# Padded diagonal scores, kept rows of x, early w_out slabs and moved bf16 copies in a decoder layer on eight cores

**Profiler page.** One profiled execution on the slowest core, in us unless ns is written; L12 is line 12 of the kernel. 1 busy time (PEld: TensorE's weight loads), 2 busy tenths in 40 slices (PEclk: granted clock), 3 DMA queues, 4 the chain that ended last, 5 costly groups with the idle time before them and its releaser, 6 DMA issues.

```text
span 3705.9 us, 54129 instructions; the slowest of 8 cores (3692.1 to 3705.9 us)
## 1 busy us (share of the span) xinstructions
PE 3611.3 (97%) x20872; PEld 1896.8 (51%) x20872; DVE 1427.8 (39%) x2165; ACT 1047.3 (28%) x1493; POOL 207.4 (6%) x392
## 2 busy tenths in 40 slices
PE   7989899999999999999999999999999999999999
PEld 4544666548555485554654444444444444444444
DVE  3562343623435234334334444441115555553001
ACT  2531135511565115674212222220102222221000
POOL 0000000000000000000000000000000000000000
PEclk9999999999999999999999999999999999999999
DMA  9898999999844998429964434456655434434564
GB/s 187 143 149 155 231 156 146 153 159 266 144 79 87 158 268 141 77 41 184 239 140 77 83 69 81 79 104 153 147 120 118 87 69 74 86 69 80 119 126 108
DMA packets 98314, 477.10 MB, mean 129 GB/s; under 512 B 11024, under 2 KB 11280, under 8 KB 54672
## 3 DMA queue, kind: packets, MB, share of 16 engines
q0 software_dynamic: 54720, 369.12, 56.7%
q1 hardware_dynamic: 43344, 104.51, 9.1%
HBM read 770.34 MB, written 46.14 MB: 220 GB/s over the span
## 4 chain that ended last, share of the span: by engine, by line
PE 91%; DMA 5%; ACT 1%; DVE 1%; issue 1%; SPq 0%; DVEq 0%; ACTq 0%; POOLq 0%
PE ps L645 33%; PE ps L475 26%; PE ps L660 16%; PE ps L487 10%; PE ps L536 3%; PE ps L523 2%; DMA sb_wr<-w_in 1%; DMA sb_wr<-w_sgu_out 1%; ACT sb_scr L898 1%; DMA sb_tf<-x 1%; DMA h_mid<-sb_tf 1%; DMA sb_scr<-h_mid 1%; PE ps L455 1%; DMA sb_scr<-x 0%; PE ps L462 0%
## 5 line engine op out<-in xcount | busy, mean ns | idle before, releaser
L645 PE MATMUL ps<-sb_kT,sb_wr 128*128 128x512 bf16 x5632 | 1216.1, 379 | 1.4 <-DVE sb_tf L1199 0.8
L645 PEld LDWEIGHTS ps<-sb_kT,sb_wr 128*128 128x128 bf16 x5632 | 550.9, 98 | 665.9 <-issue 2.1
L475 PE MATMUL ps<-sb_aT,sb_wr 128*128 128x512 bf16 x3584 | 824.2, 379 | 4.3 <-ACT sb_tg L832 2.5
L475 PEld LDWEIGHTS ps<-sb_aT,sb_wr 128*128 128x128 bf16 x3584 | 339.0, 98 | 421.5 <-issue 40.3
L940 ACT ACTIVATE sb_scr<-ps,sb_pp 128x1024 f32<-128x1024 f32 x176 | 212.0, 1204 | 1077.4 <-PE ps L645 1077.4
L1211 DVE SCALAR_TENSOR_TENSOR sb_scr<-ps,sb_pp,sb_scr 128x1023 f32<-128x1023 f32 x176 | 225.8, 1283 | 573.3 <-ACT sb_scr L940 573.3
L898 ACT ACTIVATE sb_scr<-ps 128x1024 bf16<-128x1024 f32 (+1 forms) x320 | 276.7, 896 | 96.1 <-PE ps L523 92.3
L487 PE MATMUL ps<-sb_wr,sb_mg 128*128 128x256 bf16 x2048 | 230.3, 275 | 16.6 <-DVE sb_tf L1199 15.9
L1243 DVE TENSOR_TENSOR sb_tf<-ps,sb_tf 128x512 f32<-128x512 f32 x64 | 44.3, 692 | 522.1 <-PE ps L660 522.1
L487 PE MATMUL ps<-sb_wr,sb_aT 128*128 128x256 bf16 x2048 | 231.2, 276 | 7.8 <-DVE sb_aT L966 7.8
L1217 DVE SCALAR_TENSOR_TENSOR sb_scr<-ps,sb_pp,sb_scr 128x1022 f32<-128x1022 f32 x176 | 225.6, 1282 | 12.9 <-DVE sb_carry L1214 0.4
(11 more groups left out here) (137 smaller groups left out, 2527.8 us busy)
## 6 DMA issues: line engine op xcount, KB each, us to landing
sb_wr<-w_in POOLq DMA_DIRECT2D x136, 1024.0 KB, 10.3
sb_wr<-w_up POOLq DMA_DIRECT2D x88, 1024.0 KB, 9.7
sb_wr<-w_down POOLq DMA_DIRECT2D x40, 1024.0 KB, 9.3
sb_wr<-w_out_bf POOLq DMA_DIRECT2D x29, 1024.0 KB, 9.3
sb_wr<-w_sgu_out POOLq DMA_DIRECT2D x32, 512.0 KB, 9.5
sb_wr<-w_att_out POOLq DMA_DIRECT2D x32, 512.0 KB, 9.5
sb_tf<-x SPq DMA_DIRECT2D x64, 256.0 KB, 9.3
h_mid<-sb_tf SPq DMA_DIRECT2D x64, 256.0 KB, 10.8
```

Of the source, the lines that this page charges most:

```text
L475: ins = e.matmul(bank(key), lhsT=wv[:, kc, half * 128:(half + 1) * 128], rhs=src[:, kc, :], start=(kc == 0), stop=(kc == kd - 1))
L645: ins = e.matmul(bank(key), lhsT=wv[:, kc, (jj % 2) * 128:(jj % 2 + 1) * 128], rhs=cTv[:, kc, 512 * h:512 * h + 512], start=(kc == 0), sto ...
```

**Starting point.**

| what | value |
|---|---|
| time, median of 3 runs | 3707.59 us (3706.52 to 4221.84) |
| profiled execution, its own time | 3707.49 us |
| its span (slowest core; all cores 3692.1 to 3705.9) | 3705.9 us |
| TensorE busy | 3611.3 us (97%) |
| VectorE, ScalarE busy | 1427.8, 1047.3 us |
| TensorE busy in 0 to 60 us; DMA share | 34.42 us; 0.91 |
| TensorE busy in 621 to 718 us (attention of tile 1); DMA share, rate | 90.70 us; 1.01, 134 GB/s |
| the same in 718 to 845 us (merge of tile 1) | 127.00 us; 0.95, 176 GB/s |
| the same in 1057 to 1180 us (attention of tile 2) | 115.94 us; 0.27, 46 GB/s |
| 64 score matmuls each of 384, 256, 128 columns, 64 rows: busy | 10.8, 9.1, 7.4 us |

**Task.**

```
a = rms_norm(x) * g1;  z = a @ w_in            # 9216 columns: q | k | v | u | sv | gates
q, k = rope(rms_norm(q)), rope(rms_norm(k))     # 8 heads x 2 maps x 64
p_m = softmax(causal(q_m k_m^T)), m = 0, 1      # o = (p_0 - lam * p_1) @ v, 128 per head
att = (rms_norm(o) * 0.8) @ w_att_out
sgu = (gelu(u) * (tril(w_s) @ layer_norm(gelu(sv)) + b_s)) @ w_sgu_out   # chunks of 128 tokens
h = x + (sigmoid(g_a) * att + sigmoid(g_s) * sgu) @ w_out
c = rms_norm(h) * g2;  up = causal_conv3(c @ w_up)       # 2 x 5632 columns
out = h + (gelu(up_gate) * up_val) @ w_down
```

**Modification.**

- A slab whose copy has been made by an earlier tile is read from the copy. The copies are now listed in COPIED: none in tile 0; nine behind slab gs 3 and two behind slab sg 3 of tile 1; eleven behind gs 3 and four (of w_att_out, half as large) behind sg 3 of tile 2.
- The first three slabs of w_out of tile 0 are loaded behind gs 3 of tile 0 into the part of vv that later tiles fill; their column of ones is written again after use.
- Rows 0 to 2 (of 128 tokens) of x stay in the part of kT that later tiles fill, and tile 0 adds its residual from there; row 3 is still loaded anew.
- The first slab of v is issued when row 1 has landed, the second when row 3 has; before, the first was issued at once. The transposes of rows 0 to 2 come ahead of the first block of v.
- The scores with r > 0 run over 128 rows, against a copy of q padded with zeros (qz, in tf), which VectorE makes once for each tile: two memsets and two copies.

```diff
@@ -26,6 +26,13 @@
 IDENT, ROT, BONES, TRI, ONES = range(5)
 SC_GQA, SC_GQB, SC_GKA, SC_GKB, SC_SUBG, SC_NLAM, SC_EPS, SC_T0, SC_T1, SC_T2 = range(10)
 MERGE_ORDER = (4, 0, 1, 2, 3, 5, 6, 7)
+EARLY = 3
+COPIED = (([], []),
+          ([("wo", b) for b in range(8)] + [("v", 0)], [("v", 1), ("v", 2)]),
+          ([("v", 3)] + [("ga", b) for b in (4, 0, 1, 2, 3, 5, 6, 7)] + [("gs", b) for b in (4, 5)], [("at", b) for b in (4, 0, 1, 2)]),
+          ([], []))
+FIRST_ROWS = ((0, 1, 2), (3,), (), ())
 
 class Counts:
...
@@ -171,6 +179,8 @@
         cTv = kT[:].rearrange("p (k t) -> p k t", k=16)
         vvv = vv[:].rearrange("p (j d) -> p j d", d=130)
         tff = tf[:].rearrange("p a b -> p (a b)")
+        qz = tff.bitcast(BF16).rearrange("p (m h s) -> p m h s", m=2, h=8)
...
@@ -201,9 +211,18 @@
         def ptile(n):
             return scr[:, 512 * (n % 4):512 * (n % 4 + 1)].bitcast(BF16).rearrange("p (m q) -> p m q", m=2)
+        def kept_row(n):
+            return kTv[:, :, 512 * (n + 1):512 * (n + 2)].bitcast(F32)
+        def by_heads(t):
+            return t.rearrange("p (h x) -> p h x", h=8)
         def xrow(kind, n):
-            if kind == "n1" and n in (2, 3):
-                return mg[:, 2048 * (n - 2):2048 * (n - 1)]
+            if kind == "n1" and n < 3:
+                return kept_row(n)
+            if kind == "n1" and n == 3:
+                return mg[:, 2048:4096]
             return scr[:, 2048 * (n % 2):2048 * (n % 2 + 1)]
...
@@ -253,22 +272,42 @@
 
         plan = []
+        first_block = {"q": 0, "k": 4, "v": 8, "u": 12, "sv": 16, "ga": 20, "gs": 28}
+        def slab_source(nm, ti, b):
+            copied = any((nm, b) in COPIED[t][0] + COPIED[t][1] for t in range(NTILE) if t < ti or (t == ti and nm == "wo"))
+            if nm == "wo":
+                return (wob_d if copied else w_out_d)[b]
+            if nm == "at":
+                return (wab_d if copied else w_att_d)[b]
+            return (win_bf_d if copied else w_in_d)[first_block[nm] + b]
+        def copy_place(nm, b):
+            if nm == "wo":
+                return wob_d[b], w_out_d[b]
+            if nm == "at":
+                return wab_d[b], w_att_d[b]
+            return win_bf_d[first_block[nm] + b], w_in_d[first_block[nm] + b]
         for ti in range(NTILE):
-            for nm, base in (("v", 2048), ("q", 0), ("k", 1024), ("sv", 4096), ("u", 3072)):
+            for nm in ("v", "q", "k", "sv", "u"):
                 for b in range(4):
-                    plan.append(((nm, ti, b), vb_d[b] if nm == "v" and ti > 1 else w_in_d[base // 256 + b], 16, 256))
+                    plan.append(((nm, ti, b), slab_source(nm, ti, b), 16, 256))
             for jp in range(4):
-                plan.append((("gs", ti, jp), w_in_d[28 + jp], 16, 256))
+                plan.append((("gs", ti, jp), slab_source("gs", ti, jp), 16, 256))
             for jp in range(4):
                 plan.append((("sg", ti, jp), w_sgu_d[jp], 8, 256))
             for jp in MERGE_ORDER:
-                plan.append((("ga", ti, jp), w_in_d[20 + jp], 16, 256))
+                plan.append((("ga", ti, jp), slab_source("ga", ti, jp), 16, 256))
                 if jp >= 4:
-                    plan.append((("gs", ti, jp), w_in_d[28 + jp], 16, 256))
+                    plan.append((("gs", ti, jp), slab_source("gs", ti, jp), 16, 256))
                     plan.append((("sg", ti, jp), w_sgu_d[jp], 8, 256))
-                plan.append((("at", ti, jp), w_att_d[jp], 8, 256))
+                plan.append((("at", ti, jp), slab_source("at", ti, jp), 8, 256))
             for b in range(8):
-                plan.append((("wo", ti, b), w_out_d[b] if ti == 0 and b > 4 else wob_d[b], 16, 256))
+                if ti or b >= EARLY:
+                    plan.append((("wo", ti, b), slab_source("wo", ti, b), 16, 256))
...
@@ -279,7 +318,13 @@
                     plan.append((("dn", tc, cb, s), w_down_d[cb][:, 4096 * s:4096 * s + 512 * nk], nk, 512))
         slab_no = {key: n for n, (key, _, _, _) in enumerate(plan)}
+        def early_slab(b):
+            return vv[:, 130 * 32 * (b + 1):130 * 32 * (b + 1) + 4096]
         def wview(key):
+            if key[0] == "wo" and key[1] == 0 and key[2] < EARLY:
+                return early_slab(key[2]).rearrange("p (k n) -> p k n", k=16)
             n = slab_no[key]
             _, _, kd, ncol = plan[n]
             return wr[:, n % NS, 0:kd * ncol].rearrange("p (k n) -> p k n", k=kd)
@@ -338,7 +383,8 @@
             for b in range(4):
                 for c in range(4):
                     if ti == 0 and b == 0:
-                        bank_norm("n1", c)
+                        for n in FIRST_ROWS[c]:
+                            bank_norm("n1", n)
                     banks.turn(("v", ti, b, c))
             for n in range(16):
                 banks.turn(("qk", ti, n))
@@ -520,9 +566,14 @@
                         key = ("s", ti, n, m)
                         if n < 2:
                             await_bank(e, key)
-                        e.matmul(bank(key)[:, c0:512], lhsT=kTv[64 * m:64 * m + 64, hd, j * 128:(j + 1) * 128],
-                                 rhs=qT[64 * m:64 * m + 64, hd, c0:512], start=True,
-                                 stop=True).then_inc(*C.up("pe_scores", ("made",) + key))
+                        if r > 0:
+                            e.matmul(bank(key)[:, c0:512], lhsT=kTv[:, hd, j * 128:(j + 1) * 128],
+                                     rhs=qz[:, m, hd, c0:512], start=True,
+                                     stop=True).then_inc(*C.up("pe_scores", ("made",) + key))
+                        else:
+                            e.matmul(bank(key), lhsT=kTv[64 * m:64 * m + 64, hd, j * 128:(j + 1) * 128],
+                                     rhs=qT[64 * m:64 * m + 64, hd, :], start=True,
+                                     stop=True).then_inc(*C.up("pe_scores", ("made",) + key))
                 def values(n):
                     hd, j, r = seq[n]
@@ -541,6 +592,7 @@
                 if part == "first scores":
                     e.wait_ge(*C.at(("k", ti)))
+                    e.wait_ge(*C.at(("qz", ti, 1)))
                     scores(0)
                     scores(1)
                     return
...
@@ -667,21 +720,22 @@
         def gpsimd_program(e):
             for n, (slab, src, kd, ncol) in enumerate(plan):
-                if n == 1:
-                    e.wait_ge(*C.at(("row", "n1", 3)))
+                if n < 2:
+                    e.wait_ge(*C.at(("row", "n1", 1 + 2 * n)))
                 if n >= NS:
                     e.wait_ge(*C.at(slab_read(plan[n - NS][0])))
-                if slab == ("wo", 0, 0):
-                    e.wait_ge(*C.at(("cast", 4)))
-                if slab == ("wo", 1, 0):
-                    e.wait_ge(*C.at(("cast", 11)))
+                if slab[0] == "wo" and slab[2] == 0 and COPIED[slab[1]][1]:
+                    e.wait_ge(*C.at(("copied", slab[1]) + COPIED[slab[1]][1][-1]))
                 e.dma_start(out=wr[:, n % NS, 0:kd * ncol], in_=src).then_inc(*C.up(f"slab{n % NS}", ("slab", slab), 16))
-                if slab[0] in ("gs", "sg") and slab[1] < 2 and slab[2] < 4:
-                    b = slab[2] + (4 if slab[0] == "sg" else 0) + 5 * slab[1]
-                    if b < 8 and (slab[1] or b < 5):
-                        e.dma_start(out=wob_d[b], in_=w_out_d[b]).then_inc(*C.up("bf16_copies", ("cast", b), 16))
-                    elif slab[1] and b < 12:
-                        e.dma_start(out=vb_d[b - 8], in_=w_in_d[b]).then_inc(*C.up("bf16_copies", ("cast", b), 16))
+                ti = slab[1]
+                if slab == ("gs", 0, 3):
+                    e.wait_ge(*C.at("ones"))
+                    for b in range(EARLY):
+                        e.dma_start(out=early_slab(b), in_=w_out_d[b]).then_inc(*C.up(f"early{b}", ("slab", ("wo", 0, b)), 16))
+                if slab[0] in ("gs", "sg") and slab[2] == 3:
+                    for nm, b in COPIED[ti][0 if slab[0] == "gs" else 1]:
+                        to, src = copy_place(nm, b)
+                        e.dma_start(out=to, in_=src).then_inc(*C.up("bf16_copies", ("copied", ti, nm, b), 16))
 
         def sync_program(e):
@@ -696,10 +750,10 @@
                         e.wait_ge(*C.at(("hst", n // 4, q, n % 4)))
                 src = (x_d if kind == "n1" else h_d)[n * 128:(n + 1) * 128, :]
                 lane = n % 4 if kind == "n1" and n < 4 else n % 2
-                e.dma_start(out=xrow(kind, n), in_=src).then_inc(*C.up(f"ld_row{lane}", ("row", kind, n), 16))
+                e.dma_start(out=xrow(kind, n), in_=by_heads(src) if kind == "n1" and n < 3 else src).then_inc(*C.up(f"ld_row{lane}", ("row", kind, n), 16))
             def res_load(ti, q):
-                for c in range(4):
+                for c in (3,) if ti == 0 else range(4):
                     key = ("res", ti, q, c)
                     await_slot(e, tfr, key)
```

(34 more changed lines are left out.)

**Outcome.** The edit cost 1.3% of the run time.

The changed kernel takes 3757.53 us (median), the kernel before 3707.36 us in the same measurement: the ratio is 1.0132, with a 95% interval of 1.0109 to 1.0155. It is slower by 1.3%. The profiled execution spans 3755.8 us on its slowest core.

What follows compares the result with a forecast made beforehand. The prediction took TensorE to bound the kernel, idle for only 94.6 us. From 3707.6 us, 25 us saved and 31 us lost gave 3713 us; it predicted 3712 us, between 3676 and 3742 with 8 chances in 10.

Steps and rivals of the forecast that it cites:

- Copies and slabs share one queue that lands in order: Attention of tiles 1 and 2: slab sg 0 lands only after the copies issued before it, costing 16 and 15 us.
- A copy takes 7.8 us: Queue from 634 to 684 us, full, moved 6.76 MB: 7.4 us for 1 MB; with 6 us per slab MB, about 7.8.
- The predicted waits: TensorE waiting for sg 0: 16 us in tile 1, needed about 685; 15 us in tile 2, needed near 1135.
- I take 12 us off the 15.4: Tile 0's w_out stage: three of four reloads of x disappear and three w_out slabs are early, saving 12 us.
- 6 us at the start and 7 us in tile 0's attention: Start: x rows share no engines with a slab, 6 us saved; tile 0's attention: five copies fewer, three slabs more, 7 us.
- The narrow scores come out even: Attention scores of 10.8, 9.1 and 7.4 us: the 384-wide pair grows, the 128-wide shrinks, no net change.
- -25 + 31: Whole kernel: 25 us saved at the start, tile 0's attention and w_out; 31 us lost waiting in tiles 1 and 2.
- The case for a slower kernel: Copies in a row take 11 us each, both attention stages wait about 45 us, near 3785 us; over 2% slower: chance 0.03.

**Why the prediction was wrong.**

The main cause of the outcome, slower by 1.3%, is a wait for weights in two attention stages: the copies behind slab gs 3, nine in tile 1 and eleven in tile 2, stand in the queue before slab sg 0, and TensorE stands still for 67.5 us in the mean of the cores, 72.6 us on the slowest. With the copies alone put back to one behind each slab, twelve in all, the kernel took 3701.7 us, 56 us less, and waited 22 to 25 us. With the same copies moved behind sg 3 the waits moved too, to the first ga slab, and grew to 182.0 us in the mean of cores 0 to 5 (3832.7 to 3871.2 us; cores 6 and 7 also had a low clock in tile 0, and the slowest took 3893.2 us). With four copies fewer they shrank by 39.1 us.

*"Copies and slabs share one queue that lands in order"*: right, as the waits that followed the copies show. The Trainium skill, page "DMA: Bandwidth & Descriptors", section "Two DMAs through the same engine are not ordered", says that within one queue of one DMA engine descriptors start in order, but are pipelined. By that rule, the traces agree: sg 0, issued 10.6 us after gs 3 in tile 1, was taken up 88.8 us after its issue.

*A copy takes 7.8 us*: this is the step that failed, a term of the sum sized too low. It was unmixed from a stretch of 50 us before the change in which copies and slabs lay together (6.76 MB on a full queue), with a guess of how much of that were slabs. The changed kernel shows 9.7 us where hardly anything but copies moves, and four copies fewer gave 9.8 us each. Put into the sum of that stretch, 9.7 us for a copy and 6.0 us for a slab give 3.2 MB of copies and 3.6 MB of slabs (an estimate), where 7.8 us needs over 5 MB of copies: too much of the stretch was taken for copies. The 7.8 us were besides worked out for 1 MB, and a copy is 1.05 MB. Over nine and eleven copies the difference is 17 to 22 us for each stage. The predicted waits were 16 and 15 us, 31 in all; measured were 37.7 and 34.9 us. The need was foreseen well: set against the starts of the stages, TensorE wanted sg 0 within 2 us of the predicted time in both tiles, and took it up 21 us later than predicted in both. Besides, TensorE came back from each stop at a lower clock, a cost that the sum did not have: granted was 0.50, the 1.2 GHz level, from 709 to 713 us, after 37.7 us of standing still, and 0.62 in the mean from 1199 to 1203 us; six matmuls of 512 columns took 2.72 us at the first place, where six took 1.47 us in the kernel before. Measured between the starts of the same long runs of matmuls in the two profiles (the sv projections of tiles 1 and 3), the two stages lost 76.5 us, 3.9 us more than the waits.

A figure of the Trainium skill, page "DMA: Bandwidth & Descriptors", section "Bandwidth", about 358 GB/s of HBM traffic for one core when both cores of its HBM domain stream, offers a reason. By it a slab, which reads 2.10 MB of float32, takes an estimated 5.9 us, and a copy, which reads 2.10 and writes 1.05 MB, an estimated 8.8 us if reads and writes share that rate. The traces have 6.0 and 9.7 us, so they agree for the slab, and the copy is dearer than that estimate. No run here tests the reason itself.

*"I take 12 us off the 15.4"* of tile 0's w_out stage: this term failed too. The stop did leave that stage, and the whole kernel kept little of it. The starts show 12.8 us gained at the merge of tile 0 and 13.3 us at the sv projections of tile 1, so 0.5 us for all that lies between, from one profiled core to the other. The stop came back in the v and q projections of tile 1: 14.1 us on the slowest core, 2.7 us on core 4 and none on core 6. One quarter of the reloads, row 3 of x, was still issued between the stores. Without these reloads the stop was gone on all cores, and the kernel took about 11 us less.

*6 us at the start and 7 us in tile 0's attention*: right, 7.2 and 5.6 us by the same starts.

*"The narrow scores come out even"*: right for the whole. With 64 rows again the time did not move (3755.2 and 3758.7 us). Over 128 rows their busy time rose, from 10.8, 9.1 and 7.4 us to 16.0, 12.2 and 8.8 us, and yet tile 3, from its sv projections to the channel mixer, took 399.3 us with the padding and 400.9 us without, both on core 3. The busy time of the pairs over 64 rows overlaps, so it is no measure of what they hold up.

*Tile 3*, which the prediction left out, is 13.8 us shorter on the profiled cores. It is not the copies of the gates: with the copies in their old places, and none of the gates, this stretch took 398.6 us on core 3, against 401.5 us before and 399.3 us after. On the profiled core of before, 8.2 us were a stop for the first rows of h, of which the other cores had less (0.5 to 5.4 us, 0.6 on core 3). So most of the 13.8 us is the difference between two cores.

The range of 3676 to 3742 us missed by 16 us. The sum as it was and as it came: predicted -25 + 31, measured -13.3 + 76.5 - 13.8 = +49.4 us between the profiled cores. The case for a slower kernel, named ahead with a chance of 0.03, had copies of 11 us; it was nearer to the mechanism's real size than the likeliest case, and its waits of 45 us each were too large.

**What to carry to other kernels.**

When background copies share a queue with prefetched tiles, price a pile by its length: copies times the time of one copy alone must fit between the issue of the last slab before them and the need of the first behind them. Take the price from a stretch where only copies run, or bound it by the whole mixed stretch, and don't reuse the price of a load. Before dropping such copies, look at the stages that live on them: without them here the w_out and v stages lost more than the pile had cost, so the remedy to try is a smaller pile, not none. Four copies fewer gave 32 of 50 us back, and copies spread again, one behind each slab as before the change, gave all of it and 3 to 6 us more (3701.7 us, the best that was measured). A pile behind gs 3 that fits wholly was not tried.

**What the runs showed of the hardware.**

- A copy from DRAM to DRAM that turns 2.10 MB of float32 into 1.05 MB of bf16 took 9.7 us on a full queue (9.4 us counted like the loads, by this queue's share of the engines' time), a load of the same block into SBUF 6.0 us.
- Issue is cheap and tells nothing of landing: nine copies were issued in 4.4 us and held the queue for an estimated 88 us, nine times 9.7.
- The clock in the windows view behind the 37.7 us stop:

```profile
709.00:713.00 4.00, 4.00 (x17) 1.98 (x18) 0.00 (x0) 0.00 (x0) 0.00 (x0) 0.50 1.00 152
713.00:720.00 7.00, 7.00 (x59) 4.02 (x58) 3.21 (x8) 4.11 (x6) 0.56 (x1) 0.93 1.37 174
```

- A pair of score matmuls over 64 rows, one on each half of the array, lets the next instruction start 0.32 us after it for 512 columns, where two matmuls over 128 rows take 0.43 us; for 384, 256 and 128 columns it is 0.27, 0.21 and 0.16 to 0.17 us, and over 128 rows 0.33, 0.21 and 0.12 us. So the full array wins only for the narrowest. In the timelines the next line's start shows each pair's length, here for 128 columns before, over 64 rows:

```profile
642.95 0.23 PE L523 MATMUL ps<-sb_qT,sb_kT 64*128 64x128 bf16 x2 [0.40 <-ACT sb_scr L898]
643.12 1.47 PE L475 MATMUL ps<-sb_aT,sb_wr 128*128 128x512 bf16 x6
```

And in the changed kernel:

```profile
660.72 0.49 PE L570 MATMUL ps<-sb_tf,sb_kT 128*128 128x384 bf16 x2
661.05 0.62 PE L587 MATMUL ps<-sb_vv,sb_scr 128*128 128x129 bf16 x8
662.28 0.38 PE L570 MATMUL ps<-sb_tf,sb_kT 128*128 128x256 bf16 x2 [0.61 <-ACT sb_scr L953]
662.49 1.24 PE L521 MATMUL ps<-sb_aT,sb_wr 128*128 128x512 bf16 x5
...
664.02 0.28 PE L570 MATMUL ps<-sb_tf,sb_kT 128*128 128x128 bf16 x2
664.14 0.81 PE L521 MATMUL ps<-sb_aT,sb_wr 128*128 128x512 bf16 x3
```

- VectorE's work for the padded q, two memsets of 64x2048 float32 (1.77 us each) and two copies of 64x4096 bf16 (1.24 us each) for a tile, showed nowhere in the time: without it the kernel took 3755.2 and 3758.7 us.
